# Selected attention: probabilities left unscaled, a pair's finished values multiplied by rows of reciprocal sums that TensorE writes

**Profiler page.** How to read it: one execution, slowest core, us unless ns; L and a number is a source line. 1 busy time by engine, 2 the same in 40 slices (tenths; PEclk the granted TensorE clock), 3 DMA queues, 4 the chain that set the end, 5 groups by cost and what they waited for, 6 DMA issues and landing times.

```text
span 3206.7 us, 46538 instructions
## 1 busy us (share of the span) xinstructions
PE 3122.1 (97%) x16445; PEld 2584.3 (81%) x16445; DVE 2371.4 (74%) x4403; ACT 1532.1 (48%) x2694; POOL 260.0 (8%) x238
## 2 busy tenths in 40 slices
PE   7999999999999999999999999999999999999998
PEld 6786667789999999999888877667888766678886
DVE  5998776679978858888888878967656666673344
ACT  5347764354458844444444454554223356542232
POOL 0000000000001123333322200000000000000000
PEclk9999999999999999999999999999999999999999
DMA  6242215533457799999999946322655422122222
GB/s 253 94 145 77 73 61 209 184 105 126 153 172 228 221 344 361 375 368 363 386 382 374 373 170 236 124 87 100 203 188 196 148 77 90 60 79 99 99 98 73
DMA packets 151312, 605.56 MB, mean 189 GB/s; under 512 B 16012, under 2 KB 25900, under 8 KB 133838
## 3 DMA queue, kind: packets, MB, share of 16 engines
q1 hardware_dynamic: 98080, 363.13, 31.9%
q0 software_dynamic: 34672, 207.89, 17.6%
q10 hardware_dynamic: 18366, 31.96, 2.8%
HBM read 551.27 MB, written 51.65 MB: 188 GB/s over the span
## 4 chain that ended last, share of the span: by engine, by line
PE 79%; DVE 12%; ACT 3%; DMA 2%; issue 2%; DVEq 2%; SPq 0%; ACTq 0%; POOL 0%; POOLq 0%
PE ps L442 17%; PE ps L444 17%; PE ps L443 17%; PE ps L3045 5%; PE ps L3046 5%; PE ps L3044 5%; DVE w_lo L425 3%; PE ps L3082 3%; PE ps L2905 1%; PE ps L2882 1%; DMA raw<-w_all 1%; DVE score L2450 1%; PE ps L641 1%; ACT Pm L1308 1%; PE ps L2891 1%
## 5 line engine op out<-in xcount | busy, mean ns | idle before, releaser
L442 PE MATMUL ps<-RH,w_hi 128*128 128x512 f32 (+1 forms) x2464 | 917.3, 372 | 13.1 <-DVE RL L580 5.8
L425 DVE TENSOR_TENSOR w_lo<-raw,w_hi 128x1024 fp32r<-128x1024 f32 x535 | 655.1, 1224 | 348.1 <-ACT w_hi L420 335.6
L444 PE MATMUL ps<-RH,w_lo 128*128 128x512 f32 (+1 forms) x2464 | 904.8, 367 | 0.0
L443 PE MATMUL ps<-RL,w_hi 128*128 128x512 f32 (+1 forms) x2464 | 904.4, 367 | 0.0
L420 ACT ACTIVATE w_hi<-raw 128x1024 fp32r<-128x1024 f32 x535 | 564.4, 1056 | 557.2 <-PE ps L444 386.1
L442 PEld LDWEIGHTS ps<-RH,w_hi 128*128 128x128 f32 x2464 | 463.2, 188 | 93.4 <-issue 27.4
L444 PEld LDWEIGHTS ps<-RH,w_lo 128*128 128x128 f32 x2464 | 463.1, 188 | 57.8
L443 PEld LDWEIGHTS ps<-RL,w_hi 128*128 128x128 f32 x2464 | 463.6, 188 | 55.3 <-issue 0.2
L3046 PE MATMUL ps<-w_hi,WL 128*128 128x512 f32 x768 | 299.8, 390 | 0.0
L3045 PE MATMUL ps<-w_lo,WH 128*128 128x512 f32 x768 | 299.7, 390 | 0.0
L3044 PE MATMUL ps<-w_hi,WH 128*128 128x512 f32 x768 | 299.0, 389 | 0.0
(11 more groups left out here) (407 smaller groups left out, 4233.1 us busy)
## 6 DMA issues: line engine op xcount, KB each, us to landing
raw<-w_all SPq DMA_DIRECT2D x536, 512.0 KB, 3.5
mod_in<-w_modr SPq DMA_DIRECT2D x104, 512.0 KB, 4.2
peer_gate_scratch<-Gs POOLq DMA_DIRECT2D x12, 2048.0 KB, 12.6
GL<-peer_gate_scratch POOLq DMA_DIRECT2D x32, 768.0 KB, 8.0
act_scratch<-act_out ACTq DMA_DIRECT2D x76, 192.0 KB, 2.5
act_in<-act_scratch POOLq DMA_DIRECT2D x19, 768.0 KB, 9.3
mod_up<-w_mods SPq DMA_DIRECT2D x4, 2048.0 KB, 20.1
mod_two<-w_modr SPq DMA_DIRECT2D x8, 1024.0 KB, 6.6
```

The costliest lines, as they stand in the source:

```text
L425: nc.vector.tensor_tensor(w_lo[j][:], raw[j][:], w_hi[j][:].bitcast(F32), ALU.subtract).then_inc(lo_done, 1)
L442: nc.tensor.matmul(out_ap, w_hi[slot][:, k, :], rh, start=start and x == 0, stop=False)
L443: nc.tensor.matmul(out_ap, w_hi[slot][:, k, :], rl, start=False, stop=False)
L444: last = nc.tensor.matmul(out_ap, w_lo[slot][:, k, :], rh, start=False, stop=stop and x == n - 1)
```

**Starting point.**

| what | before |
| --- | --- |
| time, median of 3 runs | 3209.67 us (3209.06 to 3210.04) |
| span of the profiled execution | 3206.7 us |
| TensorE busy over the span | 3122.1 us (97%) |
| VectorE busy | 2371.4 us (74%) |
| ScalarE busy | 1532.1 us (48%) |
| GpSimd busy | 260.0 us (8%) |
| mean granted TensorE clock | 0.994 of full speed |

**Task.**

```python
score = jnp.where(causal[None], score, -jnp.inf)
_, sel = lax.top_k(score, topk)
...
logits = jnp.einsum('bqhr,bqkr->bhqk', q_lat, kv_sel).astype(jnp.float32)
bias = rel_bias[_rel_bucket(tpos[None, :, None] - sel)]
logits = logits + jnp.transpose(bias, (0, 3, 1, 2))
logits = jnp.where(valid[:, None], logits, NEG)
p = jax.nn.softmax(logits, axis=-1).astype(h.dtype)
o_lat = jnp.einsum('bhqk,bqkr->bqhr', p, kv_sel)
return jnp.einsum('bqhr,hrd->bqhd', o_lat, w_uv)
...
return o.reshape(B, S, A_HEADS * A_V_DIM) @ w_o
```

**Change tried.** The exponentials are no longer multiplied by their reciprocal sums; they are transposed as ScalarE leaves them, so the counter "pd" goes for this stage. Instead, once a pair's values are done, VectorE takes the reciprocal of the pair's eight columns of sums at once and copies the pair's PSUM bank to head_in. TensorE then writes the reciprocals, turned into rows and spread over the 64 partitions of each head, into the same bank (pe_inverse_rows). VectorE multiplies head_in by that bank into head_sc. The two parts RH and RL are made from head_sc. The row sums use 16 columns instead of 4, the maxima 8. The last pair's inverse rows stand in the output projection, before its chunk 3.

```diff
--- before.py
+++ after.py
@@ -198,7 +198,7 @@
         MOD2 = MODX[:, 32:MODX_N]
         gain = at(124.25, "gain", [P, 8, 2])
         eps = at(124.375, "eps", [P, 2])
-        nmax = at(124.4375, "nmax", [P, 4])
+        nmax = at(124.4375, "nmax", [P, 8])
         psum_row = at(124.5, "psum_row", [P, 16])
         rrow = at(124.5625, "rrow", [P, 16])
         lam = at(124.625, "lam", [P, 8])
@@ -389,9 +389,9 @@
         tables_in, relb_made = sem("tables_in"), sem("relb_made")
         out_done = sem("out_done")
 
-        shared = ("q_ev", "k_ev", "v_ev", "vt", "vr", "s", "mx", "ex", "pd", "tp", "te", "pv", "oh", "ol")
+        shared = ("q_ev", "k_ev", "v_ev", "vt", "vr", "s", "mx", "ex", "tp", "te", "pv", "oh", "ol")
         att = [{n: sem(f"{n}_{a}") for n in shared + own}
-               for a, own in (("dsa", ("k_mm",)), ("diff", ("osq", "oss", "rt", "ort")))]
+               for a, own in (("dsa", ("k_mm",)), ("diff", ("pd", "osq", "oss", "rt", "ort")))]
         bias_in = [sem(f"bias_in{j}") for j in range(4)]
         mlp = {n: sem(f"{n}_mlp") for n in ("free", "sq", "hh", "hl", "acc")}
 
@@ -712,7 +712,11 @@
 
             made, banks = tl["made"], dense_banks[r0]
             if heads is not None:
-                pe_pair(pe, r0, 0, pairs, lambda k: pe.wait_ge(heads, k + 1))
+                def ready(k):
+                    if k == 3:
+                        pe_inverse_rows(pe, PAIRS - 1)
+                    pe.wait_ge(heads, k + 1)
+                pe_pair(pe, r0, 0, pairs, ready)
             for n in range(2 if heads is not None else 4, 6):
                 if n >= 4:
                     pe.wait_ge(x_made, made + n - 3)
@@ -1032,10 +1036,11 @@
             sc, A = nc.scalar, att[0]
 
             def exponential(u, m):
-                w, x, c = (u % TB + 1) * P, 2 * u + m, (2 * u + m) % 4
+                w, x, c = (u % TB + 1) * P, 2 * u + m, (2 * u + m) % 8
+                to = (2 * u + m) % 16
                 act.wait_ge(A["mx"], x + 1)
                 sc.activation(E2[x % 6][:, 0:w], E2[x % 6][:, 0:w], ACT.Exp, bias=nmax[:, c:c + 1], scale=-1.0,
-                              accum_out=psum_row[:, c:c + 1]).then_inc(A["ex"], 1)
+                              accum_out=psum_row[:, to:to + 1]).then_inc(A["ex"], 1)
 
             def turned(u, m):
                 p, b = u // TB, u % TB
@@ -1047,8 +1052,8 @@
                               ACT.Copy).then_inc(A["te"], 1)
 
             def heads_out(p):
-                act.wait_ge(A["pv"], 2 * p + 2)
-                sc.activation(RH[:, p, :], bank(6 + p % 2), ACT.Copy).then_inc(A["oh"], 1)
+                act.wait_ge(head_step, 4 * (PAIRS + p) + 4)
+                sc.activation(RH[:, p, :], head_sc[:], ACT.Copy).then_inc(A["oh"], 1)
 
             sc.activation(lam[:, 6:7], eps[:, 0:1], ACT.Exp)
             for u in range(2):
@@ -1061,7 +1066,7 @@
                 if u + 2 < TB * PAIRS:
                     for m in range(2):
                         exponential(u + 2, m)
-                if u % TB == 2 and u > TB:
+                if u % TB == 3 and u > TB:
                     heads_out(u // TB - 1)
             heads_out(PAIRS - 1)
 
@@ -1830,7 +1835,7 @@
 
             A = att[0]
             p, b = u // TB, u % TB
-            w, x, c = (b + 1) * P, 2 * u + m, (2 * u + m) % 4
+            w, x, c = (b + 1) * P, 2 * u + m, (2 * u + m) % 8
             tb = bias_block(dve, 0, p, m, b)
             dve.wait_ge(A["s"], x + 1)
             if u >= 3:
@@ -1846,18 +1851,24 @@
         def dve_selected(dve):
             v, A = nc.vector, att[0]
 
-            def normalised(u):
-                w, c = (u % TB + 1) * P, 2 * u % 4
-                dve.wait_ge(A["ex"], 2 * u + 2)
-                v.reciprocal(rrow[:, c:c + 2], psum_row[:, c:c + 2])
-                dve.drain()
-                for m in range(2):
-                    e = E2[(2 * u + m) % 6][:, 0:w]
-                    v.tensor_scalar(e, e, rrow[:, c + m:c + m + 1], None, ALU.mult).then_inc(A["pd"], 1)
+            def inverse_sums(p):
+                dve.wait_ge(A["ex"], 8 * p + 8)
+                c = 8 * (p % 2)
+                v.reciprocal(rrow[:, c:c + 8], psum_row[:, c:c + 8]).then_inc(head_step, 1)
+
+            def heads_in(p):
+                dve.wait_ge(A["pv"], 2 * p + 2)
+                v.tensor_copy(head_in[:], bank(6 + p % 2)).then_inc(head_step, 1)
+
+            def normalised(p):
+                dve.wait_ge(head_step, 4 * (PAIRS + p) + 3)
+                if p:
+                    dve.wait_ge(A["oh"], p)
+                v.tensor_tensor(head_sc[:], bank(6 + p % 2), head_in[:], ALU.mult).then_inc(head_step, 1)
 
             def low(p):
                 dve.wait_ge(A["oh"], p + 1)
-                v.tensor_tensor(RL[:, p, :], bank(6 + p % 2), RH[:, p, :].bitcast(F32),
+                v.tensor_tensor(RL[:, p, :], head_sc[:], RH[:, p, :].bitcast(F32),
                                 ALU.subtract).then_inc(A["ol"], 1)
 
             late_at = (6, 10, 14, 16, 18, 20, 22, 26)
@@ -1878,19 +1889,26 @@
             for m in range(2):
                 dve_biased(dve, 1, m)
             for u in range(TB * PAIRS):
-                if u % TB != 2:
-                    normalised(u)
-                if u % TB == 1:
-                    normalised(u + 1)
+                p, b = u // TB, u % TB
+                if b == 0 and p:
+                    inverse_sums(p - 1)
+                if b == 1 and p:
+                    heads_in(p - 1)
                 if u + 2 < TB * PAIRS:
                     for m in range(2):
                         dve_biased(dve, u + 2, m)
+                if b == 2 and p:
+                    normalised(p - 1)
                 if u in (TB, 2 * TB, 3 * TB):
                     lo_ahead(dve, R_DSA + 3, u // TB)
                 if u in late_at:
                     mod_late_sum(late_at.index(u))
-                if u % TB == 3 and u > TB:
-                    low(u // TB - 1)
+                if b == 0 and p > 1:
+                    low(p - 2)
+            low(PAIRS - 2)
+            inverse_sums(PAIRS - 1)
+            heads_in(PAIRS - 1)
+            normalised(PAIRS - 1)
             low(PAIRS - 1)
 
         def dve_diff(dve):
@@ -2545,7 +2563,7 @@
 
             def turn(u, m):
                 b, x = u % TB, 2 * u + m
-                pe.wait_ge(A["pd"], x + 1)
+                pe.wait_ge(A["ex"], x + 1)
                 if u:
                     pe.wait_ge(A["te"], x - 1)
                 for c in range(b + 1):
@@ -2571,11 +2589,23 @@
             for u in range(TB * PAIRS):
                 if u + 2 < TB * PAIRS:
                     scores(u + 2)
+                if u % TB == 2 and u > TB:
+                    pe_inverse_rows(pe, u // TB - 1)
                 for m in range(2):
                     turn(u, m)
                 if u % 2 == 0 and u:
                     values((u - 1) // TB, (u - 1) % TB // 2)
             values(PAIRS - 1, 1)
+
+        def pe_inverse_rows(pe, p):
+
+            pe.wait_ge(head_step, 4 * (PAIRS + p) + 2)
+            for q in range(TB):
+                for m in range(2):
+                    c = 8 * (p % 2) + 2 * q + m
+                    ins = nc.tensor.matmul(ps[VD * m:VD * m + VD, 6 + p % 2, q * P:(q + 1) * P],
+                                           rrow[:, c:c + 1].to_broadcast([P, VD]), ident[:], start=True, stop=True)
+            ins.then_inc(head_step, 1)
 
         def pe_diff(pe, tl):
             A, mm = att[1], nc.tensor.matmul
```

**Outcome.** Run time stayed within half a per cent, up by 0.16%.

The changed kernel takes 3214.15 us, the median of 20 runs (3211.13 to 3216.73); the kernel before takes 3209.36 us in 20 runs beside it (3205.48 to 3211.64). The ratio is 1.0016 with a 95% interval of 1.0010 to 1.0022: the change costs 4.8 us, or 3.2 to 7.1 us by the interval. In the session of the experiments three executions took 4387.92, 7898.4 and 8012.15 us, and the medians given there leave them out.

The account below looks back on a forecast made before the run. The prediction took TensorE to bound the selected-attention stage: 8.2 us added less about 4 us saved is about 4 us more, giving 3213.7 us, 0.13% slower, range 3210.3 to 3217.2.

Parts of the forecast that it names:

- TensorE sets the pace: Selected-attention stage: TensorE is the limiting engine, busy 9.94 of 10 us, against VectorE 9.60 and ScalarE 7.92.
- The added term: Selected attention, TensorE: sixteen new matmul records per pair, 1.03 us each set, 8.2 us more over eight pairs.
- The saved term: Selected attention: TensorE's waits for VectorE's multiplications go, plus a few tenths near the end, about 4 us saved.
- The strongest way to the other side: Pair loop: VectorE holds it back through hidden waits, over 1 us lost per pair; ends near 3206 us; chance of faster 0.04.
- The end of the stage costs nothing beyond the rows: Last pair: its longer chain runs under the output projection's first chunks, which don't need that pair; nothing charged.

**Why the prediction was right.**

The forecast was 3213.7 us, slower by less than 0.2%; the kernel takes 3214.15 us (20 runs; 3209.36 us before; ratio 1.0016).

**The main cause.** In the selected attention TensorE is full, and the change takes work from VectorE, which was only a little late, and gives TensorE new work: it writes the reciprocal sums as rows (the inverse rows). Eight sets of these rows of 1.02 us are 8.2 us more for TensorE, and only 3.1 us comes back: 2.3 us of waits that the removed scaling had caused, and 0.8 us because one of the sets runs in time that TensorE would have spent waiting for ScalarE. One subtraction shows the price: with the rows cut to two of their sixteen records, and everything else of the change kept, the kernel took 3209.08 us, which is the time of before (ratio 0.9990 to 1.0009).

**That TensorE sets the pace was right.** Five kernels give one rule: the distance from one middle pair to the next is TensorE's own 9.41 us plus what the rows add.

| kernel | VectorE scales probabilities | rows add | pair to pair |
| --- | --- | --- | --- |
| scaling removed, no rows | no | 0 | 9.41 us |
| changed, rows cut to two records | no | 0.36 us | 9.76 us |
| scaling kept, rows added before the values | yes | 0.87 us | 10.28 us |
| changed | no | 1.02 us | 10.43 us |
| changed, rows written twice | no | 1.90 us | 11.30 us |

The row with the scaling kept obeys the same sum as the others: once TensorE has 0.87 us more to do, VectorE's multiplications are hidden altogether. Only the kernel before breaks it, with 9.69 us, by its wait of 0.28 us for the scaling.

**The added term was right.** The work that the change adds to TensorE was taken as 8 x 1.03 us from the same operation in the first block's attention. The new rows take 1.02 us, in the loop and in the output projection. The measure was the distance from the rows' start to the next matmul's start, in a stage where TensorE was busy too.

**The saved term was about 1 us too high.** It was put at about 4 us: 0.3 to 0.5 us of waits for the scaling in each of seven pairs, 0.70 us in the last, and a few tenths where new work fills an old hole near the end. These pieces of the chains divide the stage at the scores behind the transposes of the first and the seventh pair and at the start of the projection. Before:

```profile
2063.80 0.85 PE ps L2538 x4
...
2122.15 0.84 PE ps L2538 x4
...
2133.85 0.43 PE ps L442
```

With the scaling removed and no rows:

```profile
2062.88 0.85 PE ps L2534 x4
...
2119.32 0.85 PE ps L2534 x4
...
2125.74 0.90 ACT P L1037 x3
...
2130.70 0.43 PE ps L442
```

In the changed kernel, where the projection starts at 2135.62:

```profile
2061.49 0.84 PE ps L2556 x4
...
2124.05 0.85 PE ps L2556 x4
```

| stretch, us | before | scaling removed, no rows | changed |
| --- | --- | --- | --- |
| second scores to the scores behind the first pair's transposes | 10.43 | 10.41 | 10.40 |
| from there over six pairs | 58.35 | 56.44 | 62.56, with six sets of rows (6.12) |
| from there to the projection | 11.70 | 11.38 | 11.57, with one set (1.02) |

Over the six pairs the scaling's waits were worth 1.91 us, 0.28 us in each of the first five and 0.49 in the sixth, less than seven times 0.3 to 0.5. At the end the removal alone gives back 0.32 us where 0.70 was put. There the seventh pair's rows cost only 0.19 us of their 1.02 (11.57 against 11.38): without them the chain runs over ScalarE's exponentials (0.90 us at 2125.74), for which the last pair's transposes wait, and the rows fill this hole. That is 0.83 us where a few tenths were put. So 2.3 us of waits and 0.8 us of the hole come back, 3.1 us in all; the errors of the parts go both ways, and that only about 1 us is left of them is in part luck. The gap of 0.57 us between the selection mask's matmuls and the transposes had misled: 0.24 us of it remains when nothing is waited for, and the 0.27 us of idle time that the profile puts before the transposes' weight loads was nearly the whole of the wait. The sum by trace is 8.2 - 3.1 = 5.1 us, against 4 forecast and 4.8 measured (3.2 to 7.1).

**The strongest way to the other side fell.** It held that VectorE, busy 9.60 of 10 us, kept the loop back through waits that the records hide, over 1 us in each pair. With all scaling taken off VectorE and no rows added, its busy time fell to 6.98 of 10 us and the pair from 9.69 only to 9.41 us (3206.48 us in all). A busy share of 96% was not a limit, because nearly all of that work ran beside TensorE's.

What made the scaling late in a middle pair was its place in VectorE's list. In the kernel before, for the transposes at 2091.76:

```profile
2089.83 1.22 DVE L1871 SCALAR_TENSOR_TENSOR mod_late<-mod_late,crow 128x1024 f32<-128x1024 f32 x1
...
2090.28 0.20 ACT L1037 ACTIVATION_READ_ACCUMULATOR P<-P,nmax 128x1 f32 x1
...
2090.97 0.16 DVE L1852 RECIPROCAL rrow<-psum_row 128x2 f32<-128x2 f32 x1
```

The exponentials and their sums were done at 2090.48, but VectorE was at the 1024-wide product for the later modulation rows and took the reciprocal only at 2090.97, 0.49 us later; six pairs have that product just there. By these lines another place for the product could have given back the 0.28 us without any rows. That is an estimate: no run moved it.

**The end of the stage costs nothing beyond the rows, as assumed.** The last pair's product, rounding and low part end at 2143.08 (the low part starts at 2142.39 and takes 0.69 us); the projection needs them for its last chunk, whose first matmul, the 25th behind the inverse rows, starts at 2146.45. TensorE is busy 10.00 of 10 us from 2140 to 2150, so nothing waits there.

**What to carry to other kernels.**

Moving a factor behind a contraction saves work on the engine that applied it. Where another engine is full, as here, that is worth only the waits it caused: look at the idle time in brackets before the engine that is full, not at the busy time that goes. If the new way needs that full engine, price its instructions by the distance between starts where the same form already runs, and compare with those waits before anything else. When a wait is small, look first at what stands in the late engine's list before the work that is waited for. That the kernel does the same operation in another stage gives its price, not its worth: no run here compared the two ways in the first attention.

**What the runs showed of the hardware.**

At some changes of the tile shape between matmuls the weight loads stand idle for 0.17 us, so the price of a group of matmuls depends on its neighbours. These are weight loads of TensorE from the timeline of the kernel with the scaling kept and the rows put before the values:

```profile
2098.32 0.64 PEld L2552 LDWEIGHTS ps<-ident,P 128*128 128x128 f32 x6
2099.13 0.85 PEld L2564 LDWEIGHTS ps<-ident 128*64 128x64 f32 x16 [0.17 <-issue]
2099.95 0.68 PEld L2571 LDWEIGHTS ps<-PT,Va 128*64 128x64 f32 x8
2100.80 0.30 PEld L2538 LDWEIGHTS ps<-Ka,Qa 64*128 64x128 f32 x4 [0.17 <-issue]
```

From 128*128 to 128*64 and from 128*64 to 64*128 there is 0.17 us of idle time; from the rows to the values, both 128*64, there is none. The sixteen records added 0.87 us in this place, next to values of their own shape, and 1.02 us in the changed kernel, where scores (64*128) stand before them and transposes (128*128) behind. A second set right behind the first, of the same shape, added 0.88 us there. The two places differ by 0.15 us, about one such gap; that the change of shape is the whole reason is argued and not shown. The Trainium skill says in "TensorEngine Tiling (Array Packing)", section "Key Properties", that changing the tiling mode, as against the tile, drains TensorE. The gaps of 0.17 us here agree with that.

Turning 1,024 numbers into rows took as long as the scores of a 512-wide block for two heads: 1.02 us beside 1.06 us in the chain of the changed kernel. Sixteen records of 128 columns and four records of 512 columns are both 2,048 columns; what is computed with them made no difference between these two. The number of columns alone is not the price, though: eight transposes, 1,024 columns through whole 128*128 tiles, took 0.87 us.

The first units of the stage run at the lower level of TensorE's clock. After TensorE had waited 2.54 us for the selection mask, the granted clock was 0.50 (1.2 GHz) from 2056 to 2058 us before the change and from 2052 to 2054 after it. The second scores, ahead of that stretch in these two executions, took 0.70 us. With the rows cut and with the rows twice they took 1.23 us, and the granted clock was already 0.50 and 0.67 in the slice from 2050 to 2052; up to the scores behind the first pair's transposes it was 11.44 and 11.38 us there, in place of 10.43 and 10.40. So single executions differ by 1 us from this alone; all distances between pairs that are compared above lie where the granted clock was 1.00.
